# Five of the twelve modulation vectors move from TensorE's matmuls to row products on GpSimd and row sums on ScalarE

## The chip, the cores and the metric

The kernel runs on one core of one Trainium2 chip. The metric is the device time of one execution in microseconds (us). The kernel before was timed in three runs: 1751.49 us median, 1751.21 to 1754.15 us.

## The reference

Two blocks run one after the other on 256 tokens of 1024 channels, each with two layers, in float32. Only the first block takes the vector `c` (1024 numbers), and only its use of `c` is touched:

```
cond = silu(c)
for l in range(2):
    mod = cond @ w_ada[l] + b_ada[l]                # w_ada[l] is 1024 x 6144
    sh1, sc1, g1, sh2, sc2, g2 = split(mod, 6)      # six parts of 1024 channels: part 0 to 5
    h = layer_norm(x) * (1 + sc1) + sh1
    x = layer_norm(a * x + g1 * mixer(h), ln1_g, ln1_b)
    h = layer_norm(x) * (1 + sc2) + sh2
    x = layer_norm(a * x + g2 * moe(h), ln2_g, ln2_b)
```

So twelve parts (layer, part) are computed, 4 MB of weights each. The mixer has a 5120-wide input projection, two kinds of attention and gates; the mixture of experts follows it.

## The kernel before

**Five programs.** Each engine has a program written out by hand, in an order fixed by its author: `program_pe` (TensorE), `program_act` (ScalarE), `program_dve` (VectorE), `program_pool` (GpSimd), and `program_sp` (SyncE), which issues nearly all loads. An engine does its instructions strictly in this order; a wait on a semaphore holds back all that is behind it on the engine. The five meet through such waits only (`up` names an event, `at` waits for it).

**The weight units.** All other weights come as units of 1 MB, [128, 2048], numbered in the order of use: for layer 0 of the first block `qa` 0 and 1 (units 0, 1), `ka` (2), `vd` (3), `vd12` 0 and 1 (4, 5), `qk` 0 to 5 (6 to 11), eight gates (12 to 19), `pb` (20), `pa` (21, 22), `out` (23 to 26), and then the experts. A unit lands in one of 6 `raw` buffers; ScalarE copies it to a high half (`hi`, L1413), VectorE subtracts to get the low half (`lo`, L2022), and TensorE multiplies three times with the halves (L586 to L588). `taken(unit)` on ScalarE and VectorE makes the halves of the unit four further on, once `taken`'s unit is spent, and `load(n)` on SyncE issues the units below n as `raw` buffers come free, 6 units ahead.

**The modulation.** A part is cut into four steps, 48 in all (`MOD_STEPS`). A step loads 512 rows by 512 columns of `w_ada` (1 MB, `load_mod`, L465), and TensorE multiplies it with silu(c), four matmuls side by side in the array (`mod_step`, L718). After two steps ScalarE takes the bank out (`mod_out`, L1498), TensorE sums over partitions with a column of ones, four matmuls (`mod_sums`, L737), and VectorE adds the bias (`mod_fin`, L2036, L2039). So there are 24 sums. `MOD_TAKEN` and `MOD_SUMMED` say between which units a step or a sum stands: steps 0 to 7 at the start, 8 and 9 after `vd`, then one after each unit (12 to 17 after `qk0` to `qk5`, 18 to 25 after the gates, 26 and 27 inside `pb`, 28 and 29 around `pa`, 30 and 31 at the turning of x, 34 and 35 at the router). Sum 4 stands after `vd12`, sum 5 after `qk1`, 6 to 12 after every second one of the later places, 13 before `pa`, 14 after `out`, 15 at the router.

**The stretch that is touched.** Layer 0 of the first block runs in this order on TensorE: `qa`, `ka`, `vd`, `vd12`, `qk0` to `qk5`, transposes of the heads (`qaT`, `kaT`), six pairs of attention heads (`scores`, `turned`, `values`) woven with the eight gates, `pb`, `pa`, `out`, then the experts. Beside it GpSimd normalises and rotates the heads of q and k (`first_block` in `program_pool`: L2826, L2827, L2879, L2851 to L2856), and then issues the load of the distance table (L2895). A softmax is spread over VectorE (maxima, division L2093) and ScalarE (`powers`, L1475). TensorE's eight PSUM banks are handed out in turn (`bank`, `leave`): a bank is given again only when its reader has taken it out, and the reader is ScalarE or VectorE.

Of the kernel before, what the change touches and what calls it, by code (L numbers as in the profile page):

```python
# [11 lines left out]
ALU = mybir.AluOpType  # L12
# [7 lines left out]
L = 2  # L20
# [15 lines left out]
def _spans(table, items):  # L36
    at = 0
    for name, n in items:
# [7 lines left out]
N_ROWS = _spans(ROWS, [("qn", 128), ("kn", 128), ("naq", 128), ("nak", 128), ("mq", 128), ("mk", 128),  # L46
                       ("ret", 512), ("rb", 16), ("dec", 16)])
# [118 lines left out]
def weight_units(dr):  # L166
# [21 lines left out]
    for l in range(L):  # L188
# [24 lines left out]
        for what, i in FF_ORDER:  # L213
# [12 lines left out]
MOD_PLACES = ["qa", "vd1", "vd2"] + [f"qk{i}" for i in range(6)] + [f"at{i}" for i in range(10)] + ["pa", "out", "xT", "rt"]  # L226
MOD_TAKEN = [{"qa": (8, 9)} | {place: (10 + i,) for i, place in enumerate(MOD_PLACES[1:22])}
             | {"x1": (31, 32, 33), "rt": (34, 35), "ff": (36, 37, 38, 39, 40)},
             {"in": (41,), "vd2": (42,), "qk1": (43,), "x1": (44, 45, 46), "rt": (47,)}]
MOD_SUMMED = [{"vd2": (4,), "pa": (13,), "xT": (14,), "rt": (15,), "moe": (16, 17), "ff": (18,)}  # L230
              | {f"qk{i}": (5 + i // 2,) for i in (1, 3, 5)} | {f"at{i}": (8 + i // 2,) for i in (1, 3, 5, 7, 9)},
              {"in": (19,), "vd1": (20,), "qk2": (21,), "rt": (22,), "moe": (23,)}]

# [6 lines left out]
def build(nc, dr):  # L240
    ctx = ExitStack()
    with ctx:
# [145 lines left out]
        def y_halves(q):  # L388

            if q == 1:  # L390
# [5 lines left out]
        mod_slot = [TB, G0, G1, AR0, AR1, AR[:, 4096:6144], T2, ada, TB, G0, G1, AR0]  # L396
        mod_slot += [ada, G0, G1, ada, G0, G1, ada, G0, ada, G0, ada] + [AR0, ada] * 3 + [AR0, AR1, ada, Bf[0], Bf[1], ada, Bf[0]]
        mod_slot += [ada, AR0, AR1, AR[:, 4096:6144], ada, AR0, ada, G0, ada, Bf[0], Bf[1], ada]

        mod_after = {s: max(r for r in range(s) if mod_slot[r] is mod_slot[s])  # L400
                     for s in range(1, 48) if any(mod_slot[r] is mod_slot[s] for r in range(s))}
# [4 lines left out]
        def mod_acc_after(j):  # L406

            return [i for i in range(j) if (i in (1, 3, 16, 18, 20)) == (j in (1, 3, 16, 18, 20))][-1:]
# [5 lines left out]
        def mod_at(l, part):  # L414

            return at("mod_cols", 2 * MOD_PARTS.index((l, part)) + 1)
# [51 lines left out]

        def program_sp(sp):
# [37 lines left out]
            for name, s in ((("qa", 1), 12), (("ka",), 13), (("vd", 0), 14), *((("qk", i), 15 + i) for i in range(5)),  # L507
# [6 lines left out]
            for g in range(4, 8):  # L514
                load(number["A", 0, "gate", GATE_ORDER[g]] + 7)
                load_mod(sp, 20 + g)
# [2542 lines left out]
```

## Time and profile before

| what | value |
|---|---|
| median of three runs | 1751.49 us |
| the profiled execution's own span | 1750.7 us (no time of a run is recorded with it; the median is 0.8 us above the span) |
| TensorE busy | 1688.2 us, 96% |
| VectorE busy | 1212.5 us, 69% |
| ScalarE busy | 941.3 us, 54% |
| GpSimd busy | 238.9 us, 14% |
| mean granted TensorE clock | 0.982 |
| loaded from memory | 390.46 MB, 224 GB/s over the span |

TensorE is PE in the rows, its weight loads PEld, VectorE DVE, ScalarE ACT, GpSimd POOL, SyncE SP; a small q behind the name is the sequencer that issues loads. Times are us from the start of the span. Busy time says how long an engine worked, not whether the end waited for it; that is read from the chain of waits and from the idle time with its releaser.

### The profile page before, as it was taken

What the parts mean: (1) busy time and instruction counts of PE and PEld (TensorE: products, weight loads), DVE (VectorE), ACT (ScalarE), POOL (GpSimd) and SP (SyncE); (2) the same over time, 40 slices, a digit from 0 to 9 for tenths busy, and PEclk for the clock granted to TensorE, in tenths of its full rate; (3) what the DMA queues carried; (4) which work ended last, traced back from release to release, by engine and by line L of the source; (5) the groups of instructions that cost most, each with busy time, mean ns of one, the idle gap of its engine ahead of it and who ended that gap; (6) DMA issues with size and microseconds to landing.
All of it is one profiled execution on the core that took longest, in us unless ns stands there. A gap on an engine that the chain in (4) does not pass through costs nothing.

```text
span 1750.7 us, 24913 instructions
## 1 busy us (share of the span) xinstructions
PE 1688.2 (96%) x10220; PEld 1428.5 (82%) x10220; DVE 1212.5 (69%) x1372; ACT 941.3 (54%) x1067; POOL 238.9 (14%) x209
## 2 busy tenths in 40 slices
PE   6999998999899999999989999999999999999999
PEld 3887885888689897788867889878888899978887
DVE  2547668899965867899987575575666656656664
ACT  4435545877644555688755463454436655445442
POOL 0420020000025002000005502000001710210000
PEclk9999998999999998999999999999999999999999
DMA  9975587999846236699947435456654634536551
GB/s 363 353 268 193 194 315 253 365 373 375 317 149 213 97 123 242 249 379 376 342 145 253 144 121 181 166 183 216 211 174 181 216 121 145 180 133 217 193 192 73
DMA packets 190912, 393.13 MB, mean 225 GB/s; under 512 B 6128, under 2 KB 110576, under 8 KB 174928
## 3 DMA queue, kind: packets, MB, share of 16 engines
q1 hardware_dynamic: 188384, 381.71, 62.1%
q0 software_dynamic: 1712, 7.50, 1.2%
q10 hardware_dynamic: 704, 2.33, 0.4%
q8 instruction: 82, 1.34, 0.3%
q14 instruction: 30, 0.25, 0.0%
HBM read 390.46 MB, written 1.05 MB: 224 GB/s over the span
## 4 chain that ended last, share of the span: by engine, by line
PE 80%; DVE 6%; issue 4%; POOL 4%; ACT 4%; DMA 1%; POOLq 0%; SPq 0%; DVEq 0%; ACTq 0%
PE ps L586 19%; PE ps L588 18%; PE ps L587 18%; PE ps L646 6%; PE ps L647 3%; PE ps L718 2%; DVE low L2022 2%; ACT whi L1413 2%; POOL TB L2963 1%; PE ps L737 1%; PE ps L920 1%; PE ps L888 1%; PE ps L903 1%; PE ps L650 1%; DMA AR<-in_w_ada 1%
## 5 line engine op out<-in xcount | busy, mean ns | idle before, releaser
L2022 DVE TENSOR_TENSOR low<-raw,whi 128x2048 fp32r<-128x2048 f32 x310 | 711.8, 2304 | 294.0 <-ACT whi L1413 291.9
L1413 ACT ACTIVATE whi<-raw 128x2048 fp32r<-128x2048 f32 x310 | 590.9, 1913 | 273.1 <-PE ps L588 202.0
L586 PE MATMUL ps<-HH,whi 128*128 128x256 f32 x960 | 275.6, 287 | 0.0
L587 PE MATMUL ps<-HH,whi 128*128 128x256 f32 x960 | 271.5, 283 | 0.0
L588 PE MATMUL ps<-HH,low 128*128 128x256 f32 x960 | 271.4, 283 | 0.0
L586 PE MATMUL ps<-whi,HH 128*128 128x512 f32 (+1 forms) x640 | 247.9, 387 | 17.7 <-DVE low L2022 7.4
L587 PE MATMUL ps<-low,HH 128*128 128x512 f32 (+1 forms) x640 | 243.6, 381 | 0.0
L588 PE MATMUL ps<-whi,HH 128*128 128x512 f32 (+1 forms) x640 | 243.5, 381 | 0.0
L586 PEld LDWEIGHTS ps<-HH,whi 128*128 128x128 f32 x960 | 183.9, 192 | 13.6 <-issue 13.6
L587 PEld LDWEIGHTS ps<-HH,whi 128*128 128x128 f32 x960 | 184.0, 192 | 0.0
L588 PEld LDWEIGHTS ps<-HH,low 128*128 128x128 f32 x960 | 183.9, 192 | 0.0
L646 PE MATMUL ps<-HH,whi 128*128 128x512 f32 x504 | 180.9, 398 | 0.0
L586 PEld LDWEIGHTS ps<-whi,HH 128*128 128x128 f32 x640 | 123.6, 193 | 50.5 <-issue 13.2
L588 PEld LDWEIGHTS ps<-whi,HH 128*128 128x128 f32 x640 | 123.0, 192 | 22.9
L647 PE MATMUL ps<-HH,low 128*128 128x256 f32 x504 | 141.4, 281 | 0.0
L587 PEld LDWEIGHTS ps<-low,HH 128*128 128x128 f32 x640 | 123.2, 193 | 20.7
L586 PE MATMUL ps<-whi,Bh 128*128 128x512 f32 x336 | 134.4, 400 | 1.6 <-DVE Bl L2148 1.6
L588 PE MATMUL ps<-whi,Bl 128*128 128x512 f32 x336 | 131.2, 390 | 0.0
L587 PE MATMUL ps<-low,Bh 128*128 128x512 f32 x336 | 131.1, 390 | 0.0
L646 PEld LDWEIGHTS ps<-HH,whi 128*128 128x128 f32 x504 | 94.8, 188 | 20.2
L647 PEld LDWEIGHTS ps<-HH,low 128*128 128x128 f32 x504 | 95.2, 189 | 3.0
L2826 POOL TENSOR_SCALAR small<-small 128x1 f32<-128x1 f32 (+2 forms) x30 | 27.1, 904 | 444.2 <-ACT AR L1814 185.3
(349 smaller groups left out, 2571.3 us busy)
## 6 DMA issues: line engine op xcount, KB each, us to landing
raw<-in_w_gu SPq DMA_DIRECT2D x80, 1024.0 KB, 5.1
raw<-in_w_ff SPq DMA_DIRECT2D x66, 1024.0 KB, 5.0
raw<-in_w_in SPq DMA_DIRECT2D x58, 1024.0 KB, 5.3
raw<-in_w_d SPq DMA_DIRECT2D x40, 1024.0 KB, 5.0
raw<-in_w_gate SPq DMA_DIRECT2D x32, 1024.0 KB, 5.4
ada<-in_w_ada SPq DMA_DIRECT2D x16, 1024.0 KB, 7.1
raw<-in_w_out SPq DMA_DIRECT2D x16, 1024.0 KB, 5.0
AR<-in_w_ada SPq DMA_DIRECT2D x13, 1024.0 KB, 9.0
```

The source lines that it names most:

```text
L586: pe.matmul(out, lhs[0], rhs[0], start=start, stop=False)
L587: pe.matmul(out, lhs[0], rhs[1], start=False, stop=False)
L588: return pe.matmul(out, lhs[1], rhs[0], start=False, stop=stop)
L646: pe.matmul(b[:, :], hi, both, start=k == 0, stop=False)
L647: pe.matmul(b[:, S:2 * S], lo, H[0][:, k, :], start=False, stop=False)
L650: ins = pe.matmul(b[:, :], hi, both, start=False, stop=True)
L718: ins = pe.matmul(b[32 * k:32 * k + 32, :], cpad[:, 4 * a + k, :], mod_slot[s][:, 512 * k:512 * k + 512], start=a == 0, stop=a == 1)
L737: ins = pe.matmul(b[:, i:i + 1], acc[:, i * P:(i + 1) * P], ones[:, 0:1], start=True, stop=True)
L888: ins = pe.matmul(b[:, qt * S:(qt + 1) * S], q[o:o + 64], k[o:o + 64], start=True, stop=True)
L1413: act.activation(wide(i, whi), wide(i, raw), ACT.Copy).then_inc(*up("w_hi", i))
L2022: dve.tensor_tensor(wide(i, low), wide(i, raw), wide(i, whi).bitcast(F32), ALU.subtract).then_inc(*up("w_lo", i))
L2826: step(pool.tensor_scalar(ap, ap, scale, eps, ALU.mult, ALU.add))
```

## The change

Five parts, (0,4), (0,3), (0,5), (1,1), (1,0), that is steps 12 to 31 and sums 6 to 15, leave TensorE. Their weights come transposed: a chunk is [128 output channels, 1024 inputs], 512 KB, forty chunks, two where a step was. GpSimd multiplies a chunk by silu(c), which now also lies in a row copied to all partitions (`row_mul`), ScalarE copies it with a running sum that gives 128 channels (`row_sum`), GpSimd adds the bias after eight of them (`row_fin`). SyncE loads the chunks (`load_rows`) at the places where it loaded the steps. Ten buffers of 512 KB are used, first four, then six, four, six of them in turn.

```diff
-MOD_SUMMED = [{"vd2": (4,), "pa": (13,), "xT": (14,), "rt": (15,), "moe": (16, 17), "ff": (18,)} | ...
+MOD_SUMMED = [{"vd2": (4,), "qk1": (5,), "moe": (16, 17), "ff": (18,)},
...
+ROW_PARTS = [(0, 4), (0, 3), (0, 5), (1, 1), (1, 0)]
+ROW_TAKEN = (("vd", 2), ("vd1", 2), ("vd2", 2), ("qk0", 2), ("qk1", 2), ("qk2", 2), ("qk3", 2), ("qk4", 2), ("qk5", 2),
+             ("at0", 2), ("at1", 2), ("at2", 2), ("at3", 2), ("at4", 2), ("at5", 2), ("at6", 2), ("at7", 2), ("pb", 2),
+             ("pa0", 4))
+ROW_PLACES = (0, 1, 2, 3) * 2 + (4, 5, 0, 1, 2, 3) * 2 + (0, 1, 2, 3) + (6, 7, 8, 9, 0, 1) * 3
...
+        def load_rows(eng, *chunks):                                    # SyncE
+            for n in chunks:
+                if n == 0:
+                    eng.wait_ge(*at("mm", "step", 7))
+                if n == 8:
+                    eng.wait_ge(*at("mm", "step", 10))
+                if n in row_after:
+                    eng.wait_ge(*at("row_dot", row_after[n]))
+                eng.dma_start(row_slot[n], dr["w_ada_t"][n // 8, n % 8]).then_inc(*up(f"row{n % 6}", n, by=16))
...
+            for name, chunks in ((("qa", 1), (0, 1)), (("ka",), (2, 3)), (("vd", 0), (4, 5)), (("vd12", 0), (6, 7)), (("qk", 0), (8, 9)),
...
                 load(number["A", 0, *name] + 7)
-                load_mod(sp, s)
+                load_rows(sp, *chunks)
+            load(number["A", 0, "gate", GATE_ORDER[2]] + 7)
+            load_rows(sp, 22, 23)
...
+            for name, chunks in ((("gate", GATE_ORDER[4]), (28, 29)), (("gate", GATE_ORDER[5]), (30, 31, 32)),
+                                 (("gate", GATE_ORDER[6]), (33, 34)), (("gate", GATE_ORDER[7]), (35, 36)), (("pb",), (37, 38, 39))):
...
+            def row_sum(n):                                             # ScalarE
+                l, part = ROW_PARTS[n // 8]
+                a = 48 * l + 8 * part + n % 8
+                act.wait_ge(*at("row_mul", n))
+                act.activation(row_slot[n], row_slot[n], ACT.Copy, accum_out=modT[:, a:a + 1]).then_inc(*up("row_dot", n))
+            def row_turn(l, place):
+                if l == 0 and place in ROW_FROM:
+                    for n in range(ROW_FROM[place], ROW_FROM[place] + dict(ROW_TAKEN)[place]):
+                        row_sum(n)
...
-                    act.dma_start(rows[:, :], dr["rows"].partition_broadcast(P)).then_inc(*up("rows_in", by=16))
+                    act.dma_start(rows[:, 0:ROWS_2], dr["rows"][0:ROWS_2].partition_broadcast(P)).then_inc(*up("rows_in", by=16))
                     lift(sid, modc(0, 1), modc(0, 0), 1)
+                    act.wait_ge(*at("c_in"))
+                    act.activation(c_row, c_row, ACT.Silu).then_inc(*up("c_row"))
...
                 for a in range(2):
                     taken("A", l, "vd12", a)
+                    row_turn(l, f"vd{a + 1}")
                 act.wait_ge(*at("mm", "vd12", l, 1, 1))
                 act.activation(vd[:, 1, S:3 * S], ps("vd12", l, 1)[:, :], ACT.Copy).then_inc(*up("pj_a", "vd12", l, 1))
                 mod_turn(l, "vd2")
                 for i in range(6):
                     taken("A", l, "qk", i)
...
                     mod_turn(l, f"qk{i}")
+                    row_turn(l, f"qk{i}")
                 for jp in range(2):
                     leave_bank(qaT[:, 2 * jp:2 * jp + 2, :], ("qaT", l, jp), "qaT", l, jp,
...
                 def next_gate(g):
                     taken("A", l, "gate", GATE_ORDER[g])
+                    row_turn(l, f"at{g}")
...
+            act.dma_start(c_row, dr["c"].partition_broadcast(P)).then_inc(*up("c_in", by=16))
...
+            def row_mul(n):                                             # GpSimd
+                pool.wait_ge(*at(f"row{n % 6}", n))
+                pool.tensor_tensor(row_slot[n], row_slot[n], c_row, ALU.mult).then_inc(*up("row_mul", n))
+            def row_fin(l, part):
+                pool.wait_ge(*at("row_dot", 8 * ROW_PARTS.index((l, part)) + 7))
...
                 if l == 0:
                     for t in range(2):
                         ln_act((*sid, t), t)
+                    pool.wait_ge(*at("c_row"))
+                    row_mul(0)
+                    row_mul(1)
                 for name, t, c0 in (("q", 0, 64), ("q", 1, 72), ("k", 0, 80)):
...
                 if l == 0:
                     pool.wait_ge(*at("mm", "step", 8))
                     pool.dma_start(TB[:, 0:1536], dr["alibi"]).then_inc(*up("alibi_in", by=16))
+                    for n in range(2, 40):
+                        row_mul(n)
+                        if n % 8 == 4 and n > 8:
+                            row_fin(*ROW_PARTS[n // 8 - 1])
+                    row_fin(*ROW_PARTS[4])
                 for m in range(4):
                     v = G[:, 512 * m:512 * m + 512]
                     pool.wait_ge(*at("pa_in", l, m))
```

## Rows read from the trace of the kernel before

**Rows 1.** The page: its span, and the chain that ended last, by engine.

```profile
span 1750.7 us, 24913 instructions
PE 80%; DVE 6%; issue 4%; POOL 4%; ACT 4%; DMA 1%; POOLq 0%; SPq 0%; DVEq 0%; ACTq 0%
```

**Rows 2.** Windows: length, busy time (instructions) of each engine, clock, DMA share, GB/s.

```profile
62.00:124.00 62.00, 62.00 (x473) 50.89 (x473) 32.19 (x24) 27.30 (x29) 32.43 (x34) 1.00 0.94 321
124.00:186.00 62.00, 61.99 (x506) 49.91 (x506) 48.63 (x97) 33.48 (x73) 0.00 (x0) 1.00 0.40 142
```

**Rows 3.** Chain of waits in order of time: start, length, what.

```profile
91.13 0.79 PE ps L737 x8
...
124.28 2.92 PE ps L888 x24
...
159.72 1.00 PE ps L718 x8
...
171.41 1.08 PE ps L920 x8
...
219.91 0.13 PE ps L588
...
239.37 0.43 PE ps L586
...
264.17 2.76 PE ps L718 x24
...
273.63 1.68 PE ps L737 x8
```

**Rows 4.** GpSimd's timeline: start, length, line, operation, operands [idle before, releaser].

```profile
67.52 0.20 POOL L2826 TENSOR_SCALAR small<-small 128x8 f32<-128x8 f32 x1 [42.97 <-DVE small L2434]
...
73.81 5.47 POOL L2879 TENSOR_TENSOR AR<-AR,rows_s 128x512 f32<-128x512 f32 x3
...
84.80 0.75 POOL L2853 TENSOR_TENSOR T<-AR,cons_s 128x256 f32<-128x256 f32 x1
...
93.54 2.79 POOL L2856 TENSOR_TENSOR AR<-T 128x256 f32<-128x256 f32 x1
...
99.89 0.33 POOL L2856 TENSOR_TENSOR AR<-T 128x64 f32<-128x64 f32 x1
100.53 0.78 POOL L2895 DMA_DIRECT2D TB<-in_alibi  x1 [0.31 <-POOL AR L2856]
```

**Rows 5.** VectorE's timeline, two of the low halves.

```profile
75.30 3.37 DVE L2022 TENSOR_TENSOR low<-raw,whi 128x2048 fp32r<-128x2048 f32 x1
...
93.17 2.56 DVE L2022 TENSOR_TENSOR low<-raw,whi 128x2048 fp32r<-128x2048 f32 x1 [4.64 <-ACT whi L1413]
```

**Rows 6.** Groups of GpSimd's instructions: count, busy us, mean ns, idle before.

```profile
L2899 POOL TENSOR_TENSOR G<-G 128x512 f32<-128x512 f32 x8 | 10.3, 1287 | 250.5 <-DVE G L2572 250.5
```

**Rows 7.** ScalarE's timeline.

```profile
11.58 1.06 ACT L1424 ACTIVATE T<-xs 128x1024 f32<-128x1024 f32 x1 [2.46 <-DMA xs<-in_x]
12.54 0.19 ACT L1424 ACTIVATION_READ_ACCUMULATOR T<-xs 128x1 f32 x1
...
77.05 1.92 ACT L1413 ACTIVATE whi<-raw 128x2048 fp32r<-128x2048 f32 x1 [1.30 <-DMA raw<-in_w_in]
...
79.35 0.59 ACT L1498 ACTIVATE AR<-ps 128x512 f32<-128x512 f32 x1
...
165.14 0.47 ACT L1475 ACTIVATE T<-ps,small 128x256 f32<-128x256 f32 x1 [1.61 <-DVE small L2086]
```

**Rows 8.** DMA issues in 37 to 62 us and in 100 to 125 us: count, size, landing.

```profile
ada<-in_w_ada SPq DMA_DIRECT2D x1, 1024.0 KB, 11.3
...
raw<-in_w_in SPq DMA_DIRECT2D x3, 1024.0 KB, 5.1
```

**Rows 9.** SyncE's and TensorE's timelines, one row of each.

```profile
56.97 2.62 SPq L465 DMA_DIRECT2D ada<-in_w_ada  x1
...
267.19 1.06 PE L1013 MATMUL ps<-cons_s,xs 128*128 128x128 f32 x8 [0.31 <-DVE xs L2120]
```

More of the change, by code:

```diff
@@ L395, in build @@
         G0, G1, AR0, AR1 = G[:, 0:2048], G[:, 2048:4096], AR[:, 0:2048], AR[:, 2048:4096]
[L396 to L401, printed above, removed]
+        mod_slot = dict(enumerate([TB, G0, G1, AR0, AR1, AR[:, 4096:6144], T2, ada, TB, AR1, G1, AR0]))
+        mod_slot |= dict(enumerate([Bf[0], Bf[1], ada, Bf[0], ada, AR0, AR1, AR[:, 4096:6144], ada, AR0, ada, G0, ada, Bf[0], Bf[1], ada], 32))
+        mod_after = {s: max(r for r in mod_slot if r < s and mod_slot[r] is mod_slot[s])
+                     for s in mod_slot if any(mod_slot[r] is mod_slot[s] for r in mod_slot if r < s)}
         def mod_acc(j):
@@ L406, in mod_acc_after @@
         def mod_acc_after(j):
-            return [i for i in range(j) if (i in (1, 3, 16, 18, 20)) == (j in (1, 3, 16, 18, 20))][-1:]
+            return [i for i in (*range(6), *range(16, j)) if i < j and (i in (1, 3, 16, 18, 20)) == (j in (1, 3, 16, 18, 20))][-1:]
+        c_row = rows[:, ROWS_2:ROWS_2 + D]
+        row_buffers = [z[:, 1024 * i:1024 * i + 1024] for z in (ada, G0, G1, AR0, AR1) for i in range(2)]
+        row_slot = [row_buffers[i] for i in ROW_PLACES]
+        row_after = {n: max(r for r in range(n) if ROW_PLACES[r] == ROW_PLACES[n])
+                     for n in range(1, 40) if ROW_PLACES[n] in ROW_PLACES[:n]}
         def mod_half(s):
@@ L414, in mod_at @@
         def mod_at(l, part):
+            if (l, part) in ROW_PARTS:
+                return at("mod_part", l, part)
             return at("mod_cols", 2 * MOD_PARTS.index((l, part)) + 1)
@@ L1789, in first_block @@
                 taken("A", l, "pb")
+                row_turn(l, "pb")
                 mod_turn(l, "at9")
@@ L2577, in first_block @@
                         taken("A", l, "pa", m // 2)
-                mod_turn(l, "out")
                 moe(l)
@@ L2862, in norm_weights @@
                 pool.dma_start(dst[:, 1024:2048], dr[b][l].partition_broadcast(P)).then_inc(*up("lnb_in", l, which, by=16))
+            def row_mul(n):
+                pool.wait_ge(*at(f"row{n % 6}", n))
+                pool.tensor_tensor(row_slot[n], row_slot[n], c_row, ALU.mult).then_inc(*up("row_mul", n))
+            def row_fin(l, part):
+                a = 48 * l + 8 * part
+                o = modc(l, part)
+                pool.wait_ge(*at("row_dot", 8 * ROW_PARTS.index((l, part)) + 7))
+                if part in (1, 4):
+                    step(pool.tensor_tensor(o, o, col("b_ada", a, 8), ALU.add))
+                    pool.tensor_scalar(o, o, 1.0, None, ALU.add).then_inc(*up("mod_part", l, part))
+                else:
+                    pool.tensor_tensor(o, o, col("b_ada", a, 8), ALU.add).then_inc(*up("mod_part", l, part))
             def first_block(l):
@@ L2904, in first_block @@
                 roots(l, "out", sid)
+                if l == 0:
+                    pool.wait_ge(*at("row_dot", 39))
+                    pool.dma_start(rows[:, ROWS_2:N_ROWS], dr["rows"][ROWS_2:N_ROWS].partition_broadcast(P)).then_inc(*up("rows2_in", by=16))
                 norm_weights(l, "ff", "ln2_g", "ln2_b", T2[:, :], "H_lo", "S", l, 3)
```

55 lines of the change are left out of this document (27 added, 28 removed).

## The prediction

> **What bounds the kernel now.** I read the page's chain first: 80% of it is TensorE, 4% each ScalarE and GpSimd [rows 1]. Then the windows of the stretch that the change touches: from 62 to 124 us TensorE is busy in all 62 us at full clock, and from 124 to 186 us as well, while VectorE reaches 48.63 of 62, ScalarE half, and GpSimd, once its heads are rotated, nothing [rows 2]. The chain in order of time then shows what a step and a sum cost: a step is 1.00 us between two units (as at 159.72), a sum 0.79 us, with matmuls around them [rows 3]. So what TensorE sheds here is worth its full length, as long as nobody else becomes late. GpSimd's timeline says what it is doing when the first chunks come: one long piece of work from 67.52 to 100.2 us, and the load of the distance table at 100.53 [rows 4].
>
> **What goes.** Steps 12 to 30 are 19 of about 1.00 us; step 31 is a third of the piece of 2.76 us at 264.17, 0.92 us: 19.9 us together. Sums 6 to 14 are nine of 0.79 to 1.02 us (the shortest for all), sum 15 is 1.68 us [rows 3]: 8.8 us. Ten evictions of 0.59 us leave ScalarE [rows 7], off the path. In all 28.7 us of TensorE. Of these, steps 12 to 17 and sums 6 and 7 (7.6 us) stand before the first attention scores at 124.28 us, the rest (21.1 us) behind.
>
> **What is added.** No row shows a product of 1024 columns on GpSimd. One of 512 takes 1.29 us, one of 256 takes 0.75 us undisturbed [rows 4, 6], so 2.11 ns a column and 2.36 us for 1024; the upper end is twice the 512, 2.58 us. I take 2.36 us, as the slope leaves the start-up out. ScalarE's sum is the copy of 1024 columns with its accumulator read, 1.06 + 0.19 = 1.25 us [rows 7]. Forty of each: 94 us and 50 us, on engines that have room on average. The bytes of the weights are the same. The broadcast of c adds 0.52 MB at the start, some 1.6 us at 321 GB/s [rows 2], and 0.51 MB less is loaded with the other rows at 42 us, so that all that lands after 57 us lands as before; the last 0.5 MB comes late, beside other work. The two silu values and the bias adds cost nothing that is waited for.
>
> **The lock.** GpSimd's product of 256 columns at 93.54 us took 2.79 us instead of 0.75, and the low half at 93.17 ran to 95.73, 0.60 us before it [rows 4, 5]: it did nothing while VectorE read two operands. The other way, the low half at 75.30 us took 3.37 us where others took 2.29, beside GpSimd's three products from 73.81 [rows 4, 5]. I take it that a product and a low half exclude each other whole: per low half GpSimd loses 2.29 us.
>
> **The wait that is added.** ScalarE meets chunks 2 and 3 right after the high half of unit 8 (77.05 us is that of unit 9, behind it [rows 7]). But GpSimd's program has products 2 to 39 behind the rotation of the heads and the distance table. So ScalarE stands from 77 us until GpSimd is through, and behind it on ScalarE are the high half of unit 9, the eviction of `vd12`, that of step 11 (79.35 us [rows 7]), and with it sum 5, which TensorE meets at 91.13 us [rows 3].
>
> When is GpSimd through? Before, the load in place of chunks 0 and 1 was issued at 56.97 us and landed 11.3 us later [rows 8, 9], at 68.3; a first half of it lands 1.4 us earlier, 66.9. Products 0 and 1 then take GpSimd to 66.9 + 2 x 2.36 = 71.6 us; its old work starts there instead of at 67.52, 4.1 us late. That work was 32.7 us long, in which five products met a low half for about 2 us each: one in the piece of 5.47 us, where 3.3 would do, and four like that at 93.54. Now units 9 to 11 have no high half yet, so that two meet one: 26.7 us, to 98.3. With 0.3 + 0.8 us for the table [rows 4] product 2 starts at 99.4 and product 5 ends at 99.4 + 4 x 2.36 = 108.8. ScalarE sums it (1.25) and takes out `vd12` and step 11 (2 x 0.59): 111.3 us. TensorE, which had come to sum 5 at about 91.7 us (1.6 later by the start, 1.0 earlier without step 12), idles 20 us. That price is bounded from below by an undisturbed GpSimd (4 us less) and from above by products of 2.58 us (1.3 us more).
>
> **Then GpSimd's pace.** `qk0` to `qk5` each have two sums before the next unit's high half on ScalarE, and VectorE makes one low half in each: 2 x 2.36 + 2.29 = 7.0 us a place, against 6.0 us for a unit on TensorE and 1.92 + 0.59 + 2 x 1.25 = 5.0 us for ScalarE. After product 5 there are six places to product 17: 108.8 + 6 x 7.0 + 0.5 (a bias add) = 151.3 us. The third pair of banks for the scores of the first two heads is the one that `qaT` leaves, and ScalarE takes that out behind sum 17: 151.3 + 1.25 + 0.6 = 153.2. Before, that pair of scores began two thirds into the piece of 2.92 us at 124.28, at 126.2 [rows 3]. So the attention starts **27 us late**. Without the lock ScalarE's 5.0 us would set the pace: 12 us less. On SyncE chunks 4 to 7 wait for sums 0 to 3 and hold back unit 11 and what follows until 106 us; it lands by 110 and its high half is due at 117, so this costs nothing unless ScalarE's pace sets in. VectorE's two new waits, for sums 15 and 23, come long after these.
>
> **What is given back.** (1) Up to gate 3: steps 18 to 21 and sums 8 and 9, 5.6 us. But chunks 22 and 23 are issued only when gate 2 is done, behind a unit of 1 MB. In the old times gate 2 ends at 159.72 [rows 3], 2.8 us earlier without 18, 19 and sum 8: 156.9. A load on a free queue lands in 5.1 us [rows 8], the two chunks 1.4 us apart behind it, at 163.8 and 165.2; two products to 168.5, the sum to 169.8, with a low half in between 172. ScalarE's exponentials of the fourth pair, at 165.14 before [rows 7], wait for that and last 1.8 us, and behind them is the copy that TensorE's values at 171.41 [rows 3] need: 1.5 us later than before. So nothing is given back here, and 1.5 us are lost: +28.5. (2) From gate 4 to the end of `pb`: steps 22 to 26 and sums 10 and 11, 6.6 us, less 1 us for ScalarE's fuller turns: +22.9. (3) From `pb` to `out`: before, 219.9 to 239.37 us [rows 3], 19.5. Now chunks 37 to 39 are issued when `pb` is done, behind a unit: 5.1 + 3 x 1.4 + 0.5 to issue, then product (2.4), sum (1.25), bias add (0.5), the merge that waits for it (1.29) and its two halves (1.3): 16.5. Steps 27 to 29 and sums 12 and 13 go, 4.6 us, but only 3.0 come: +19.9. (4) Sum 14 and steps 30 and 31 hide behind VectorE, for which the second turning of x waits at 267.19 [rows 9]; ScalarE's saved eviction and earlier start give 1.5 there, sum 15 gives 1.7: +16.7.
>
> **The softmax.** VectorE has 24 divisions in the attention and is busy 48.63 us of 62 [rows 2]; now about half of GpSimd's time there is products. No row shows a division beside a product. If none meets, 0; if each of the 24 waits half a product half of the time, 14 us, of which a part is on the path. I take 1 us: +17.7. The Trainium skill ("SBUF — State Buffer", Who interferes with whom) says that a VectorE instruction in a two-port mode, which a tensor-scalar between SBUF tiles can enter, shuts GpSimd out for its whole length and the other way round. That no run here shows; by it the sum would end some 8 to 10 us higher, which is the third rival.
>
> **Sum.** 1750.7 + 17.7 = 1768.4 us for the span of such an execution, and the median lies 0.8 us above: **1769 us**.
>
> **The rivals.** *The lock costs GpSimd little* (it runs between the low halves, as ScalarE and VectorE wait for each other): the pace is ScalarE's, 12 us less: 1757. For it: VectorE works only 32.19 of the 62 us up to 124 [rows 2]; against it: the low half of the next unit always becomes ready while GpSimd has a product to do.
> *Faster, as the engines' room suggests.* The place is GpSimd's old work: with both no meeting in it (the five waits of 2 us gone) and no lock after it, product 5 ends at 104.8, ScalarE's pace brings the third scores to 104.8 + 6 x 5.0 + 1.9 = 136.7, 10.5 us late; and if then chunks 22, 23 and 37 to 39 come in time, 5.6 + 6.6 + 4.6 + 3.2 = 20 us come back: 1742. It decides at 20 us: if the attention starts less late than that, the change wins. For it: TensorE is the bound everywhere else. Against: two of GpSimd's products were held 2 us at a time.
> *The divisions wait for products*: +10 us, 1779. For it: VectorE's 78% there; against: its chain has TensorE's gates to hide behind.
> That the change doesn't do what it says would show as 20 steps still in the list of L718; the diff leaves no such way.
>
> **Chances.** Forecast 0.65 (1762 to 1776); lock small 0.12 (1750 to 1762); faster 0.10; divisions 0.13 (1776 to 1790). The range from 1753 to 1785 leaves out the faster case, the low end of the second and the top of the third. What a measurement can tell from no change is 0.2%, 3.5 us. Faster by more than that: the rival's 0.10 and 0.01 of the second; within: 0.04 of the second and third; slower: the rest, 0.85.
>
> **What would show it.** ScalarE's wait before the sum of chunk 2 should last 24 to 27 us and end near 102, on GpSimd's product; TensorE's wait before sum 5 about 20 us, ended by ScalarE. Products should take 2.4 us alone and up to 4.7 beside a low half. The scores should start near 150. ScalarE's wait for product 22 should be some 5 us. If GpSimd's product 2 starts before 95 us, if the products' mean is under 2.5 us with low halves beside them, or if TensorE idles less than 15 us before the scores in all, the forecast fails.

## The result, and the profile after

The changed kernel takes **1787.87 us** (median of four runs, 1786.49 to 1791.75) against 1752.59 us for the kernel before beside it: a ratio of 1.0204, 95% interval 1.0189 to 1.022. The forecast was 1769 us, 1753 to 1785: the sign was right, about half of the loss was seen.

The page: span, busy time, and the chain by engine, as in [rows 1].

```profile
span 1785.0 us, 24531 instructions
PE 1667.9 (93%) x9980; PEld 1422.2 (80%) x9980; DVE 1239.7 (69%) x1358; ACT 979.7 (55%) x1138; POOL 352.3 (20%) x257
...
PE 69%; POOL 11%; DVE 7%; issue 5%; ACT 4%; DMA 3%; SPq 0%; POOLq 0%; DVEq 0%; ACTq 0%
```

TensorE works 20.3 us less and the span is 34.3 us longer. GpSimd's part of the chain is up from 4% to 11%. The windows of [rows 2], after:

```profile
62.00:124.00 62.00, 41.62 (x276) 35.98 (x275) 30.53 (x17) 26.01 (x36) 52.26 (x44) 0.81 0.68 232
124.00:186.00 62.00, 51.90 (x399) 45.84 (x398) 42.91 (x47) 40.46 (x66) 37.42 (x16) 0.89 0.51 181
```

Column by column: TensorE, busy in all of both windows before, idles 30 us, and its granted clock is no longer full; GpSimd is busy 52 of 62 us. GpSimd's timeline (start, length, operands, idle before and its releaser):

```profile
67.14 4.76 POOL L2910 TENSOR_TENSOR ada<-ada,rows_s 128x1024 f32<-128x1024 f32 x2 [41.09 <-DMA ada<-in_w_ada_t]
...
99.49 4.65 POOL L2910 TENSOR_TENSOR G<-G,rows_s 128x1024 f32<-128x1024 f32 x2
...
116.51 8.01 POOL L2910 TENSOR_TENSOR G<-G,rows_s 128x1024 f32<-128x1024 f32 x2 [3.13 <-DMA G<-in_w_ada_t]
...
143.26 8.76 POOL L2910 TENSOR_TENSOR ada<-ada,rows_s 128x1024 f32<-128x1024 f32 x2
...
193.51 4.88 POOL L2910 TENSOR_TENSOR G<-G,rows_s 128x1024 f32<-128x1024 f32 x2 [19.01 <-DMA G<-in_w_ada_t]
...
238.42 8.96 POOL L2910 TENSOR_TENSOR AR<-AR,rows_s 128x1024 f32<-128x1024 f32 x2
...
259.06 7.09 POOL L2910 TENSOR_TENSOR AR<-AR,rows_s 128x1024 f32<-128x1024 f32 x3
...
267.56 1.26 POOL L2966 TENSOR_TENSOR G<-G 128x512 f32<-128x512 f32 x1
```

The reader is to see three things: products 0 and 1 at 67.14, and 2 and 3 only at 99.49, behind the rotation; pairs that take 4.65 us in one place and 8 to 9 in another; and the first merge (L2966: GpSimd adds the gated outputs of `pb` and `pa` in four quarters, and `out` multiplies the sum) at 267.56, with no idle time before it, where it stood at 228.59 us before. ScalarE's and TensorE's timelines show who waited:

```profile
101.87 1.06 ACT L1535 ACTIVATE G<-G 128x1024 f32<-128x1024 f32 x1 [25.42 <-POOL G L2910]
...
153.11 1.55 ACT L1493 ACTIVATE AR<-ps 128x512 f32<-128x512 f32 x3
```

```profile
111.04 1.84 PE L761 MATMUL ps<-ones,AR 128*128 128x1 f32 x8 [20.39 <-ACT AR L1522]
...
147.02 3.78 PE L912 MATMUL ps<-AR 64*128 64x256 f32 x16 [6.92 <-ACT AR L1493]
153.83 2.08 PE L912 MATMUL ps<-AR 64*128 64x256 f32 x8 [3.02 <-ACT AR L1493]
```

Sum 5 comes at 111.04 instead of 91.13 [rows 3], the third pair of scores at 153.83 instead of 126.2. By stages (the end of a gate, counted from 0, of `pb` and of `out`'s first unit is read from the load that it releases on SyncE; the forecast of the first merge is worked out from its terms, as `pb` and 13.9 us):

| end of | before | after | later by | forecast |
|---|---|---|---|---|
| wait for the third scores | 126.2 | 153.8 | 27.6 | 27 |
| gate 4 | 185.7 | 218.35 | 32.7 | 28.5 |
| `pb` | 220.06 | 250.73 | 30.7 | 22.9 |
| wait for the first merge | 228.59 | 267.56 | 39.0 | 28.3 |
| wait for the start of `out` | 239.30 | 271.17 | 31.9 | 19.9 |
| `out`, first of its four units | 253.23 | 291.70 | 38.5 | 19.9 |
| execution | 1750.7 | 1785.0 | 34.3 | 17.7 |

Up to the scores the sum held; it went wrong behind them, up to `out`. The rows of `out`, before and after: the first merge before (the one after is shown above), the fourth merge, TensorE's first matmul of `out`, and the load behind its first unit.

```profile
228.59 1.28 POOL L2899 TENSOR_TENSOR G<-G 128x512 f32<-128x512 f32 x1 [127.27 <-DVE G L2572]
...
242.04 1.28 POOL L2899 TENSOR_TENSOR G<-G 128x512 f32<-128x512 f32 x1 [2.07 <-DVE G L2572]
...
239.30 0.50 PE L586 MATMUL ps<-whi,HH 128*128 128x512 f32 x1
...
253.23 8.49 SPq L498 DMA_DIRECT2D raw<-in_w_gu  x4
```

```profile
280.97 1.29 POOL L2966 TENSOR_TENSOR G<-G 128x512 f32<-128x512 f32 x1 [2.06 <-DVE G L2616]
...
271.17 0.77 PE L610 MATMUL ps<-whi,HH 128*128 128x512 f32 x1 [6.44 <-DVE G L2616]
...
291.70 8.49 SPq L520 DMA_DIRECT2D raw<-in_w_gu  x4
```

From the first merge to the fourth it is 13.4 us in both kernels. Before, TensorE began `out` 10.7 us behind the first of them, during the third, and waited for none; now it begins 3.6 us behind the first and goes at their pace. Two rows of the windows behind the scores (columns as above), and two groups of VectorE's instructions (count, busy us, mean ns, idle before) from 151 to 303 us, a division and the scaling of a maximum:

```profile
153.00:156.00 3.00, 2.17 (x9) 1.43 (x9) 0.09 (x1) 2.94 (x6) 3.00 (x2) 0.50 0.00 0
...
202.00:205.00 3.00, 3.00 (x13) 1.92 (x14) 2.12 (x5) 0.37 (x1) 1.01 (x1) 0.50 0.00 0
```

```profile
L2138 DVE TENSOR_SCALAR T<-T,small 128x256 f32<-128x256 f32 x16 | 8.6, 580 | 0.3
...
L2131 DVE TENSOR_SCALAR small<-small 128x2 f32<-128x2 f32 x12 | 5.4, 452 | 0.4
```

The same two groups before, from 124 to 265 us:

```profile
L2093 DVE TENSOR_SCALAR T<-T,small 128x256 f32<-128x256 f32 x16 | 4.9, 350 | 0.3
...
L2086 DVE TENSOR_SCALAR small<-small 128x2 f32<-128x2 f32 x12 | 2.0, 170 | 0.4
```

After the waits that end at 153.83 and 201.98 us TensorE comes back at 0.50 of the clock (its 1.2 GHz level) where it ran at 1.00 before; the clock is full again at 160 and at 208. Later waits of 0.9, 1.2 and 2.5 us, between 218 and 240, left it at 1.00. By the windows 153 to 160 and 202 to 208 (0.66 in 156 to 160, 0.75 in 205 to 208) that is 2.4 and 2.2 us of work lost. And the small instructions of VectorE take 0.58 and 0.45 us on average where they took 0.35 and 0.17.

### The profile page after: what moved, and what is told of

Read it like the earlier page. It is cut to its first block, busy times and chain, and to the rows that moved or that the text cites. A ratio compares the mean times of both kernels' runs of the same rounds, so it can differ in the third digit from the quotient of the medians.

```text
span 1785.0 us, 24531 instructions
## 1 busy us (share of the span) xinstructions
PE 1667.9 (93%) x9980; PEld 1422.2 (80%) x9980; DVE 1239.7 (69%) x1358; ACT 979.7 (55%) x1138; POOL 352.3 (20%) x257
## 3 DMA queue, kind: packets, MB, share of 16 engines
q10 hardware_dynamic: 848, 2.33, 0.4%
## 4 chain that ended last, share of the span: by engine, by line
PE 69%; POOL 11%; DVE 7%; issue 5%; ACT 4%; DMA 3%; SPq 0%; POOLq 0%; DVEq 0%; ACTq 0%
PE ps L610 17%; PE ps L612 16%; PE ps L611 16%; PE ps L670 6%; PE ps L671 3%; DVE low L2067 3%; POOL ada L2910 2%; ACT whi L1437 2%; POOL G L2910 1%; POOL AR L2910 1%; POOL TB L3035 1%; PE ps L944 1%; PE ps L912 1%; DMA G<-in_w_ada_t 1%; DMA AR<-in_w_ada 1%
## 5 line engine op out<-in xcount | busy, mean ns | idle before, releaser
L2067 DVE TENSOR_TENSOR low<-raw,whi 128x2048 fp32r<-128x2048 f32 x310 | 730.0, 2363 | 294.5 <-ACT whi L1437 292.6
L610 PE MATMUL ps<-whi,HH 128*128 128x512 f32 (+1 forms) x640 | 249.0, 389 | 27.6 <-DVE low L2067 9.3
L610 PEld LDWEIGHTS ps<-whi,HH 128*128 128x128 f32 x640 | 123.7, 193 | 62.7 <-issue 19.9
L612 PEld LDWEIGHTS ps<-whi,HH 128*128 128x128 f32 x640 | 123.3, 193 | 22.9
L611 PEld LDWEIGHTS ps<-low,HH 128*128 128x128 f32 x640 | 123.5, 193 | 20.5
```

The source lines that it names most:

```text
L610: pe.matmul(out, lhs[0], rhs[0], start=start, stop=False)
L611: pe.matmul(out, lhs[0], rhs[1], start=False, stop=False)
L612: return pe.matmul(out, lhs[1], rhs[0], start=False, stop=stop)
L2067: dve.tensor_tensor(wide(i, low), wide(i, raw), wide(i, whi).bitcast(F32), ALU.subtract).then_inc(*up("w_lo", i))
```

## The experiments

All times stand beside runs of the kernel before on the same chip, 1752.2 to 1753.0 us. The intervals reach 1.6 to 3 us to either side, so a difference of two or three us between two of these kernels is not told from none.

### Ahead of the attention: rate, order, or the buffers?

**half_products**

```diff
-pool.tensor_tensor(row_slot[n], row_slot[n], c_row, ALU.mult)...
+pool.tensor_tensor(row_slot[n][:, 0:512], row_slot[n][:, 0:512], c_row[:, 0:512], ALU.mult)...
```

> The changed kernel with each product made on 512 of the 1024 columns (half of the modulation products are left out), all waits, loads and sums as they were. Theory (GpSimd's products and their exclusion with the low halves set the pace of 7.0 us a place): a product takes 1.29 us alone, a place 2 x 1.29 + 2.29 = 4.9 us, under TensorE's 6.0; TensorE's wait before sum 5 falls from 20.4 to about 15.5 us, the third pair of scores comes at about 137 instead of 153.8, the wait at 196 shrinks by 2 and the merge's by 9: 1787.9 - 17 - 2 - 9 = 1760. Rival (ScalarE's 80 us of sums and evictions, or the loads, set the pace): the scores not before 147 and the time at 1775 or more.

1763.57 us, ratio 1.0062 (1.0045 to 1.0079). The wait before sum 5 fell to 14.3 us as expected, but the copies of `qaT` came at 141.34, 11.8 us earlier where 17 were forecast. GpSimd now waits for loads:

```profile
114.67 2.64 POOL L2910 TENSOR_TENSOR G<-G,rows_s 128x512 f32<-128x512 f32 x2 [6.31 <-DMA G<-in_w_ada_t]
```

A chunk's load is issued behind the sum that frees its buffer, so with four to six buffers the turn of load, product and sum is the next limit (GpSimd waits 15.7 us in all for chunks from product 6 up to the copies): 39 us from product 5 to those copies, 6.5 us a place, where the changed kernel has 7.4.

**products_between**

```diff
                 for name, t in (("q", 0), ("q", 1), ("k", 0), ("k", 1)):
...
+                    if l == 0 and name == "q":
+                        row_mul(2 + 2 * t)
+                        row_mul(3 + 2 * t)
...
-                    for n in range(2, 40):
+                    for n in range(6, 40):
```

> Products 2 and 3 stand ahead of the first rotation of the heads on GpSimd, 4 and 5 ahead of the second; nothing else is moved. Theory: the 27 us before the attention are GpSimd's whole work up to product 17 (26 us of old work, 18 products, and the low halves it waits for), whatever its order: the wait before sum 5 shrinks from 20.4 us to 10 to 14, but the third pair of scores stays at 153.8 within 3 us and the time at 1787.9 within 4. Rival (the cost is the order, products 2 to 39 behind the rotation): the scores at 135 to 140 and the time near 1770.

1786.96 us, 1.0201 (1.0184 to 1.0218). TensorE's wait before sum 5 and ScalarE's copies of `qaT`:

```profile
103.93 1.84 PE L761 MATMUL ps<-ones,AR 128*128 128x1 f32 x8 [14.03 <-ACT AR L1522]
```

```profile
152.87 1.55 ACT L1493 ACTIVATE AR<-ps 128x512 f32<-128x512 f32 x3
```

The visible wait shrank by 6.4 us and the copies stayed where they were (153.11). So the 20 us before sum 5 are not a cost by themselves: they are where GpSimd's whole work first shows, and what is taken from that wait returns in later ones (TensorE waits 6.8 us for one low half at 131.68, where the changed kernel has no such wait).

**early_small**: products 2 to 17 on 64 columns (`k = 64 if 2 <= n < 18 else 1024`).

> The changed kernel with products 2 to 17, those ahead of the attention, on 64 of 1024 columns (the rest of these products is left out); loads, waits and sums as they were. Theory (GpSimd's work ahead of the attention is most of the 27 us, the rest the order behind the rotation and the ring of four buffers, each load behind a sum): the copies of qaT at 137 to 140 instead of 153.1, 13 to 16 us less, 1772 to 1775. Rival (GpSimd's rate alone): at 130 or before, 1765 or less.

1778.03 us, 1.015 (1.0134 to 1.0167): 9.8 us less. The copies of `qaT` came at 143.02, outside the bounds of both theories, and 1.7 us later than with half products. With products of 0.32 us the third pair of scores still comes at 143.74, 17.5 us late: the stand behind the rotation (ScalarE waits 23.83 us, to 100.02; products 0 and 1 are whole here, and product 2 comes at 99.65, at 97.26 in half_products) and the buffers (GpSimd waits 31.0 us in all for chunks from product 6 up to the copies) hold it. So the forecast's 27 us have three limits close behind one another, and to shorten sixteen of the products, with what they hold up on VectorE, gives 10.

### Beside the softmax

**at3_four** (eight load semaphores in turn instead of six go with it)

```diff
-             ("at0", 2), ("at1", 2), ("at2", 2), ("at3", 2), ...
+             ("at0", 2), ("at1", 2), ("at2", 0), ("at3", 4), ...
```

> Sums 22 and 23 on ScalarE stand behind the exponentials of the fourth pair (place at3, four sums there) instead of ahead of them (at2). Theory: in the changed kernel TensorE idles 6.0 us from 196 to 202 for them and comes back at the lower clock until about 206 (2.2 us more); both go, so 1787.9 - 8 = 1780, and the merge of the first quarter, at 267.6, comes at about 260. Rival (the four sums in one place hold ScalarE as long, or GpSimd's backlog of products 28 to 39 ends where it did): the merge stays within 2 us of 267.6 and the time at 1786 to 1788.

1786.46 us, 1.0195 (1.0178 to 1.0212): 1.4 us less, which the intervals do not tell from nothing, so the rival on the size. But its reason is not the one that either theory gave: ScalarE no longer stands, and VectorE does. Its timeline, and TensorE's waits from 155 to 290 (line waited for: us, times, longest):

```profile
196.74 4.10 DVE L2138 TENSOR_SCALAR T<-T,small 128x256 f32<-128x256 f32 x2
...
200.95 2.52 DVE L2138 TENSOR_SCALAR T<-T,small 128x256 f32<-128x256 f32 x2
```

```profile
PE ps L927 <- DVE T L2138: 4.5, 3, 2.0
```

Two pairs of divisions, 0.62 us each pair when alone, take 4.10 and 2.52 us beside products 22 to 25 (193.4 to 203.1). In these rows a division waits until the running product of GpSimd has ended.

**three_parts**

```diff
-ROW_PARTS = [(0, 4), (0, 3), (0, 5), (1, 1), (1, 0)]
+ROW_PARTS = [(0, 5), (1, 1), (1, 0)]
-ROW_TAKEN = (("vd", 2), ... ("pb", 2), ("pa0", 4))
+ROW_TAKEN = (("at1", 2), ("at2", 2), ("at3", 2), ("at3b", 2), ("at4", 2), ("at5", 2), ("at6", 2), ("at7", 2), ("pb", 2), ("out", 6))
...
+... "at0": (18,), "at1": (19,), **{f"qk{i}": (12 + i,) for i in range(6)}, ...     # steps 12 to 19 stay
...
```

> Only three of the five parts go to GpSimd and ScalarE (24 chunks, the first loaded when step 18 is through); steps 12 to 19 and sums 6 to 9 stay on TensorE as before, so no product stands ahead of the attention; the last four products stand behind merges, as in tail_mended. TensorE sheds steps 20 to 31 and sums 10 to 15, some 17 us, of which about 9 up to the end of pb. Theory (most of the loss was the 18 products ahead of the attention and the backlog at the end): scores at 124 to 126 as before, 1743 to 1749, under the kernel before. Rival (products beside the softmax cost VectorE's divisions and low halves as much as TensorE sheds there): 1750 or more.

1757.83 us, 1.0029 (1.0017 to 1.0041): the rival. TensorE is at full clock with no wait up to 160 us, so the attention starts on time. Then VectorE's timeline shows

```profile
172.50 3.10 DVE L2144 TENSOR_SCALAR T<-T,small 128x256 f32<-128x256 f32 x2
...
175.70 4.61 DVE L2144 TENSOR_SCALAR T<-T,small 128x256 f32<-128x256 f32 x2
...
227.26 8.68 DVE L2073 TENSOR_TENSOR low<-raw,whi 128x2048 fp32r<-128x2048 f32 x1 [3.50 <-ACT whi L1438]
```

and GpSimd's, beside the last of these,

```profile
217.39 11.66 POOL L2917 TENSOR_TENSOR AR<-AR,rows_s 128x1024 f32<-128x1024 f32 x4 [9.52 <-DMA AR<-in_w_ada_t]
228.96 4.83 POOL L2917 TENSOR_TENSOR ada<-ada,rows_s 128x1024 f32<-128x1024 f32 x2
```

Four divisions take 7.7 us in place of 1.2, beside six products in a row from 168.37 to 182.5, and a low half of 2.29 us takes 8.68: it stands until GpSimd's last product ends at 233.8. Without any delay ahead of the attention the trade with GpSimd still loses 5.5 us.

### From pb to out

**tail_behind**: products 36 to 39 and their bias additions behind the four merges on GpSimd, sums 36 to 39 behind ScalarE's broadcast.

```diff
-                    for n in range(2, 40):
+                    for n in range(2, 36):
...
                     pool.tensor_tensor(v, v, ...).then_inc(*up("p_merged", "A", l, m))
+                if l == 0:
+                    for n in range(36, 40):
+                        row_mul(n)
...
```

> Products 36 to 39 stand behind the four merges on GpSimd and their sums behind the broadcast on ScalarE. Theory: the first merge waits in the changed kernel for GpSimd's backlog of products (it is busy without a break from 224.8 to 267.4 us), not for the gates' product on VectorE, which ends at 257.9; it should run at about 258, 9.7 us earlier, and the time fall by 9 to 10, to 1778. Rival (loads or ScalarE set the start of out, or the second turning of x gives it back): less than 3 us, 1785 or more.

1790.73 us, 1.0222 (1.0205 to 1.0239): no gain. The merge did come 7.8 us earlier (259.80), but the load of the norm's rows behind the products went from 283.94 to 289.23 us, and TensorE waited 12.3 us for the two turnings of x (its transposes for the router, one half of the tokens each). This edit tested two things at once.

**both** (at3_four with tail_behind)

> Both edits, sums 22 and 23 behind the fourth exponentials and products 36 to 39 behind the merges. If the two losses are separate they add: 1787.9 - 8 - 9.7 = 1770. If one is the cause of the other: about 1778 to 1780.

1790.05 us, 1.0214 (1.0193 to 1.0236). It carries the same fault and says nothing on the sum of the two.

**tail_mended**: 36 and 37 between merges 1 and 2, 38 and 39 behind the loads of the norm's rows.

> As tail_behind, but GpSimd's order is merges 0 and 1, products 36 and 37, merges 2 and 3, the loads of the norm's rows, products 38 and 39, so that nothing of the turning of x stands behind a product. In tail_behind the first merge did run 7.8 us earlier (259.8 instead of 267.6), and the load of the norm's rows stood at 289.2 behind products 36 to 39 (283.9 in the changed kernel). Theory: with that mended the 7.8 us reach the end, 1780. Rival: the turning of x, whose engines meet three products, gives them back: 1785 or more.

1780.68 us, 1.0169 (1.0152 to 1.0186): 7.2 us less. GpSimd's timeline:

```profile
257.81 1.28 POOL L2966 TENSOR_TENSOR G<-G 128x512 f32<-128x512 f32 x1 [3.75 <-DVE G L2617]
261.16 1.29 POOL L2966 TENSOR_TENSOR G<-G 128x512 f32<-128x512 f32 x1 [2.06 <-DVE G L2617]
262.42 5.19 POOL L2911 TENSOR_TENSOR AR<-AR,rows_s 128x1024 f32<-128x1024 f32 x2
270.43 1.29 POOL L2966 TENSOR_TENSOR G<-G 128x512 f32<-128x512 f32 x1 [2.82 <-DVE G L2617]
```

The first merge now has idle time before it and waits for VectorE: 9.75 us earlier, as worked out. Of these 2.6 go to products 36 and 37 (merge 2 stands 12.6 us behind merge 0, where it was 10.1).

**both_mended** (at3_four with tail_mended)

> The edit of at3_four (sums 22 and 23 behind the fourth exponentials) and that of tail_mended together, all products on GpSimd. Alone they took 1.4 and 7.2 us off 1787.9. Theory (two separate losses, and the first one only moves from ScalarE to VectorE's divisions, which run beside products 22 to 25): they add, 1779. Rival (the backlog of products at the end hid what the first one gains): 1774 or less.

1777.77 us, 1.014 (1.0125 to 1.0156): 10.1 less where the parts gave 1.4 and 7.2. The two losses add; the 1.5 us more lie within the intervals.

**late_small**: products 18 to 39 on 64 columns (`k = 64 if n >= 18 else 1024`).

> The changed kernel with products 18 to 39, those beside and behind the attention, on 64 of 1024 columns (the rest of these products is left out). Theory: VectorE's divisions, maxima and router weights no longer wait for a product (about 4 us of TensorE's waits), sum 22 comes 2.5 us earlier (the load lands at 193 to 196 as before), and the first merge no longer waits for GpSimd (9.7 us): 16 us less, 1770 to 1774. Rival (in that stretch the late loads and TensorE's lower clock after each wait are the loss): less than 10, 1778 or more.

1773.24 us, 1.0122 (1.0105 to 1.0138): 14.6 us less, near the theory. Gate 4 ends 2.7 us earlier than in the changed kernel (215.61), `pb` 8.0 (242.73), and the first merge runs 13.4 us earlier:

```profile
254.17 1.27 POOL L2967 TENSOR_TENSOR G<-G 128x512 f32<-128x512 f32 x1
```

Here GpSimd waits for each of the last chunks, so this merge, 11.4 us behind `pb`, shows what the loads alone cost; with a last product of 2.35 us in place of 0.32 it would be 13.5 (an estimate from these rows).

### What TensorE sheds

**small_steps**, made from the kernel before

```diff
+                    n = 16 if 12 <= s < 32 else 512
-                    ins = pe.matmul(b[32 * k:32 * k + 32, :], cpad[:, 4 * a + k, :], mod_slot[s][:, 512 * k:512 * k + 512], ...)
+                    ins = pe.matmul(b[32 * k:32 * k + 32, 0:n], cpad[:, 4 * a + k, :], mod_slot[s][:, 512 * k:512 * k + n], ...)
...
-                for i in range(4):
+                for i in range(1 if 6 <= j < 16 else 4):
```

> The kernel before with steps 12 to 31 on 16 of 512 columns and sums 6 to 15 on one of four (these ten half parts of the modulation are left out); loads, waits and evictions as they were. It shows what TensorE sheds at most. Theory: 28.7 us, of which the last three steps and sum hide partly behind VectorE: 24 to 27 less, 1726 to 1729. Rival (waits behind the removed work eat it): less than 15, 1738 or more.

1739.19 us, 0.9921 (0.9905 to 0.9938): 13.8 us less, the rival. A step of 16 columns still takes 0.25 us, and `pb` ends 14.6 us earlier (205.49): fifteen steps by 0.75 and six sums by about 0.6 are 14.9, so up to there the work is worth nearly its full length. Behind `pb` nothing more comes, though in all some 21 us of TensorE's work go (twenty steps, ten sums): TensorE waits 2.5 and 1.1 us for the loads of the last steps and 2.6 for the turning of x.

### The same products on VectorE

**products_on_vector**

```diff
             def row_mul(l, place):                      # now in program_dve
...
+                        dve.wait_ge(*at(f"row{n % 8}", n))
+                        dve.tensor_tensor(row_slot[n], row_slot[n], c_row, ALU.mult).then_inc(*up("row_mul", n))
...
+                    row_mul(l, f"qk{i}")                # ahead of the low half of each place
                     taken("A", l, "qk", i)
```

> All forty products on VectorE, two ahead of the low half of each place (four behind the last merge); the sums stay on ScalarE, the last four behind the broadcast; chunks 22 and 23 are loaded one gate earlier; GpSimd makes only the five additions of the biases. A low half of 2048 columns takes 2.29 us, so a product of 1024 about 1.15, 46 us in all. Theory: the loss lies in GpSimd (its rate, its order and its exclusion with VectorE), not in what TensorE hands over: no wait of 20 us before sum 5, the scores at 118 to 124, the merge at 210 to 215, the time 1730 to 1738. Rival (VectorE, 48.6 us of 62 before in the attention, becomes the bound or ScalarE's 50 us of sums do): 1752 or more.

1752.3 us, 0.9997 (0.9986 to 1.0008): 35.6 us better than the change and equal to before. The wait before sum 5 is 3.1 us, the copies of `qaT` come at 129.65. But two products take 3.98 us beside GpSimd's rotation and 2.51 alone:

```profile
75.45 3.98 DVE L2084 TENSOR_TENSOR ada<-ada,rows_s 128x1024 f32<-128x1024 f32 x2
...
106.89 2.51 DVE L2084 TENSOR_TENSOR ada<-ada,rows_s 128x1024 f32<-128x1024 f32 x2
```

The theory that the loss lies in GpSimd holds; its time, 1730 to 1738, does not. The later place of the last four sums and the earlier load of chunks 22 and 23 are part of this edit; both_mended, which mends the same two places in its own way and keeps the products on GpSimd, stands at 1777.77 us, so some 25 us are left for the engine.

**fused_on_vector**

```diff
-dve.tensor_tensor(row_slot[n], row_slot[n], c_row, ALU.mult).then_inc(*up("row_mul", n))
+dve.scalar_tensor_tensor(out=row_slot[n], in0=row_slot[n], scalar=1.0, in1=c_row, op0=ALU.mult, op1=ALU.mult,
+                         accum_out=modT[:, a:a + 1]).then_inc(*up("row_dot", n))
```

> As products_on_vector, but VectorE makes product and sum in one instruction, so that ScalarE's forty sums (50 us) go as well. In products_on_vector TensorE waited 9.9 us in all for ScalarE up to 200 us (before sum 5, before the scores and before values), and 5.3 for VectorE. Theory: ScalarE's sums are what holds the engines there; the 9.9 us go, the time is 1740 to 1745 and under the kernel before. Rival (VectorE is full: 21 to 23 us of 24 up to the attention, so nothing can come earlier): 1750 or more.

1752.96 us, 0.9997 (0.9988 to 1.0006): nothing, the rival. 50 us of ScalarE's work were off the path. TensorE's waits for ScalarE up to the scores went, and new ones for VectorE's and GpSimd's heads came.

**fused_spread**

```diff
                 divided(0)
                 gate(0)
-                row_mul(l, "at0")
                 scored(1)
...
                 divided(1)
+                row_mul(l, "at0")
...
                 for m in range(4):
+                    row_mul(l, f"pa{m}")
                     dve.wait_ge(*at("mg_hi", "A", l, m))
```

> As fused_on_vector, but the products of the places at0 to at3 stand where VectorE waits for TensorE's turned blocks (behind the divisions of pairs 1 and 3, behind the values of pair 1, behind the last divisions) instead of ahead of the scores' maxima, and the last four one each between the merges instead of ahead of the turning of x. In fused_on_vector TensorE waits 8.8 us for the softmax from 130 to 200 and 6.4 us for the second turning of x. Theory (the places of the products in VectorE's order, not its load, hold TensorE): about 4 of the 8.8 and 6 of the 6.4 go, 1741 to 1745. Rival (VectorE is full whatever the order): 1750 or more.

**1746.39 us**, 0.9965 (0.9952 to 0.9977): under the kernel before by 0.35%, the only version with the whole modulation that is. TensorE's wait for the second turning of x in fused_on_vector, and then here:

```profile
PE ps L1038 <- DVE xs L2179: 6.4, 1, 6.4
```

```profile
PE ps L1038 <- DVE xs L2177: 3.1, 1, 3.1
```

and those for the softmax fell from 8.8 to 5.5 us, 6.6 in all. That the time fell by 6.6 as well is in part luck: gate 4 ends 6.9 us earlier (184.57 instead of 191.47), as the clock, 0.83 and 0.68 in 140 to 150 and 170 to 180 us of fused_on_vector, is 1.00 in both here; 3.4 of that are lost again by `out`'s first unit (249.01 instead of 252.48), where products now stand between the merges; and the 3.3 of the second turning come behind it. VectorE has the same work in both, so it was not simply full.

## Why the prediction was half right

**The 27 us ahead of the attention: right.** Products 0 and 1 at 67.1 (66.9 forecast), product 2 at 99.49 (99.4), 2.33 us a product alone (2.36), ScalarE's wait 25.4 us to 101.87 (24 to 27, near 102), TensorE's wait 20.4 (20), the copies that free the third pair of banks at 153.11 (153.2). The lock showed as bounded: a product beside a low half takes up to 4.51 us. A part came out otherwise: products 6 to 17 lost 0.8 us each to low halves, where 1.15 was taken, and 3.1 us of waiting for a load and a bias addition of 2.25 us filled the rest, so that the total agrees to 1 us is in part luck. products_between bears out that GpSimd's total counts; early_small shows that order and buffers stood right behind it.

**Step (1), up to gate 3: 4.2 us short.** The stall was as forecast in kind: the exponentials of the fourth pair at 199.58, 34 us later, behind product 22, and the values at 201.98. What the sum did not hold is the clock: 2.4 us behind the scores and 2.2 behind this stall at half speed. The forecast's rows of before had no such wait, and its terms were all taken at full clock.

**Step (2), gate 4 to pb: 5.6 us were to come back, 2.0 did,** and the term of 1 us for the softmax was the mis-sized one with it. VectorE lost 3.7 us in divisions, 3.4 in scalings of maxima and 4.4 in the router's weights (5.2 us for three instructions of 0.28), of which TensorE, which waited for nothing there before, saw 4.6 us as waits:

```profile
PE ps L944 <- DVE AR L2525: 2.5, 1, 2.5
...
PE ps L944 <- DVE pt_s L2525: 1.2, 1, 1.2
PE ps L927 <- DVE T L2138: 0.9, 1, 0.9
```

The 6.6 us that TensorE sheds there less these 4.6 are the 2.0. late_small gives 5.3 us back between gate 4 and the end of `pb`. The forecast had this as a rival with the right place, at 10 us about twice the price, and gave it 0.13. The Trainium skill ("SBUF — State Buffer", Who interferes with whom), cited there, says that whoever issues first holds the shared ports for its whole instruction; the trace agrees, at 2.4 us for a division of 0.35.

**Step (3), pb to out: the step that failed, 10.8 us by the first unit of `out`.** Two of its terms were wrong.

The larger is the overlap of `out` with the merges. The forecast let `out` begin 2.6 us behind the first merge and then last as long as before, 13.9 us to its first unit. But the other three merges follow at their own pace, and TensorE now begins before they are there: 3.6 us behind the first merge, then 20.5 us to the first unit, with 3.7 us of waits for halves of the merges and of weights, and a clock of 0.50 up to 274 us. From the first merge to the first unit it is 24.1 us, where the forecast has 16.2. That span is 24.1 to 24.6 us in the kernel before, in the changed one and in eight of the experiments, wherever the first merge falls (217 to 268 us), and longer only where an edit puts products among the merges or behind them: 26.6 to 26.7 with two of GpSimd's between them (tail_mended, both_mended, three_parts), 25.6 to 27.8 in tail_behind, both and fused_spread. So `out` gets through its first unit a fixed time behind the first merge, and the 10.7 us that TensorE had in hand before are not there to be used.

The other is GpSimd's queue. The forecast let products 37 to 39 wait for their loads alone, which puts the first merge 13.9 us behind `pb`. The loads took what it said (late_small), but GpSimd was not free: from 224.80 to 266.1 it made products 28 to 39 without a break, five of them held up by a low half (two of these, single in their rows, took 4.23 and 4.50 us), and the first merge stood behind them, 16.8 us after `pb` (8.5 before).

```profile
224.80 4.23 POOL L2910 TENSOR_TENSOR ada<-ada,rows_s 128x1024 f32<-128x1024 f32 x1 [7.08 <-DMA ada<-in_w_ada_t]
```

The forecast had worked out such a backlog for the places ahead of the attention and did not work it out here, where the same two products and a low half meet in each gate. The chain of waits goes through this queue and the merges, not through `pb`. Along it, the first unit of `out` is 18.6 us later than forecast: 4.2 up to gate 4, 6.5 in the queue up to the first merge, 7.9 behind it. tail_mended, which takes products 36 to 39 out of the way of the first merge, moves the merge by 9.75 and the time by 7.2.

**Step (4): right,** 4.2 us came back where 3.2 were forecast. From `out`'s first unit to the second turning of x it takes 13.96 us as before, with TensorE waiting 3.10 us where it waited 0.31 [rows 9]; so sum 14 and steps 30 and 31 were hidden, as the forecast said, and all of the gain lies behind.

```profile
305.66 1.94 PE L1037 MATMUL ps<-cons_s,xs 128*128 128x128 f32 x8 [3.10 <-DVE xs L2165]
```

**What TensorE sheds:** 28.7 us by its rows; the measured busy time fell by 20.3, part of what is left being run at half clock. small_steps shows the shed work worth nearly its length up to `pb` and nothing behind. The forecast had put 3.0 and 3.2 us there.

**The rivals.** "Lock small" and "faster" fell; "divisions wait" came nearest, 1779, and was still 9 us short, since the merges, the backlog and the clock came with it. The bounds left these out, so the range ended 3 us too low.

**Open:** no run separates GpSimd's rate from the way it and VectorE hold each other up, as smaller products take away both; ScalarE's forty sums were not taken out alone with the products on GpSimd; and no run held TensorE's clock up through the waits of the changed kernel, so the 4.6 us of step (1) are worked out from the windows.

## What to carry to other kernels

An engine that is idle on average is not free when its instructions and another engine's hold each other up: here each GpSimd product of 2.35 us was also up to 2.4 us of VectorE, and 94 us of products cost more than the 28.7 us of TensorE that they replaced; most of that work left out with nothing in its place gave 13.8 (small_steps). When a stage is worked out as paced by a helper engine, carry that pace through to the last thing queued behind it on the helper, not only to the first: `out` could start behind the first merge, but not end before the fourth. And a wait in a stage that had none can cost more than its length: 2.2 and 2.4 us of clock came on top of two of the waits here, nothing on top of the three shorter ones.

## What the runs showed that was not expected

- GpSimd can hold VectorE off for several instructions in a row: one low half of 2.29 us took 8.68 us while products followed one another (three_parts).
- VectorE's smallest instructions are held as well: the scaling of two numbers per partition, 0.17 us, took 1.98 us in the changed kernel. The maximum between two such scalings, which reads from PSUM, took its usual 0.68 us beside the same two products:

```profile
213.38 1.98 DVE L2131 TENSOR_SCALAR small<-small 128x2 f32<-128x2 f32 x1
215.28 0.68 DVE L2130 TENSOR_REDUCE small<-ps 128x2 f32<-128x512 f32 x1
215.99 1.75 DVE L2131 TENSOR_SCALAR small<-small 128x2 f32<-128x2 f32 x1
```

- VectorE's product with running sum takes 1.22 us for 1024 columns and 0.08 us for the accumulator's read (1.74 us beside GpSimd's rotation); GpSimd's product and ScalarE's sum take 2.35 and 1.25 us for the same.
